# Second expert weights issued from GpSimd's own DMA queue instead of SyncE's

### What does this kernel compute?

```python
def moe_ffn(h, router_w, router_b, w1, b1, w2, b2):
    B, S, D = h.shape                      # 1, 256, 1024
    t = h.reshape(B * S, D)
    logits = (t @ router_w + router_b).astype(jnp.float32)
    top_v, top_i = lax.top_k(logits, TOP_K)
    top_w = jax.nn.softmax(top_v, axis=-1)
    gate = jnp.sum(jax.nn.one_hot(top_i, N_EXPERTS, dtype=jnp.float32) * top_w[..., None], axis=1)
    gate = gate.astype(t.dtype)
    out = jnp.zeros_like(t)
    for e in range(N_EXPERTS):             # w1[e] is 1024 x 2048, w2[e] is 1024 x 1024
        hid = t @ w1[e] + b1[e]
        x_glu = jnp.minimum(hid[:, ::2], SWIGLU_LIMIT)
        x_lin = jnp.clip(hid[:, 1::2], -SWIGLU_LIMIT, SWIGLU_LIMIT)
        act = x_glu * jax.nn.sigmoid(SWIGLU_ALPHA * x_glu) * (x_lin + 1.0)
        out = out + gate[:, e:e + 1] * (act @ w2[e] + b2[e])
    return out.reshape(B, S, D)
```

### Which lines change?

SyncE now issues units 0 to 3 alone, in the order of the experts, each when its slot is free. GpSimd, behind its few vector operations, issues units 4 and 5 on its own queue: unit 4 of expert E when `o_half` of E-1 has been reached, unit 5 at `o_full` of E-1. The lag of two experts, the switch at expert 24 and the four pieces of the last unit are gone, and with them the waits of `down` for pieces.

```diff
--- before.py
+++ after.py
@@ -51,7 +51,6 @@
 UNITS2 = 6
 W2_AT = 4
 TWICE = (0, 1, 2, 3)
-LAGGING = 24
 
 
 VEC = {}
@@ -251,7 +250,7 @@
  y_part decay_done sums_done D_ready k_sq rk_done tilde_done lg_ss lg_exp
  state_done y_sq ob_done mix_done router_ready x1_r x1_done sel_done gat_done scratch_free
  first_half P_ready PG_ready turned_full PG_full gather_full up_half h_full h_out bank6_out bank7_out x_ready t_ready
- pat_set pat_zero last0_in last1_in last2_in q_half rdiag_done a_step a_ready o_half o_full y_full y_left y_right""".split()
+ pat_set pat_zero q_half rdiag_done a_step a_ready o_half o_full y_full y_left y_right""".split()
 
 
 class Arena:
@@ -554,24 +553,11 @@
                                      (router_b, ins["router_b"].partition_broadcast(P)), (b2_sb[0:NE], ins["exp_b2"])):
                         sp.dma_start(dst, src).then_inc(s["small_in"], 16)
 
-            def reload(k, E, e, j):
-
-                ago = 2 if j in TWICE else 1
-                if j == W2_AT:
-                    sp.wait_ge(s["o_half"], E + 1)
-                elif j == W2_AT + 1:
-                    sp.wait_ge(s["o_full"], E + 1)
-                else:
-                    sp.wait_ge(s["h_full" if j % 2 else "up_half"], (E - ago) * 2 + (j // 2 + 1))
-                load(k, e, j)
-
-            def reload_expert(k, E, e, before, ago=1):
-                for j in (0, 1):
-                    reload(k, E, e, j)
-                for j in (W2_AT, W2_AT + 1):
-                    reload((k + ago) % 2, E - ago, before, j)
-                for j in (2, 3):
-                    reload(k, E, e, j)
+            def reload(k, E, e):
+
+                for j in range(W2_AT):
+                    sp.wait_ge(s["h_full" if j % 2 else "up_half"], (E - 2) * 2 + (j // 2 + 1))
+                    load(k, e, j)
 
             filled(sp, ("branch", BRANCHES[-2], KD - 2))
             load(0, 0, 1)
@@ -581,42 +567,19 @@
             sp.wait_ge(s["mix_done"], 8)
             load(1, 1, 0)
             load(1, 1, 1)
-            sp.wait_ge(s["first_half"], 1)
-            load(0, 0, W2_AT)
             filled(sp, ("out", 1, 1))
-            load(0, 0, W2_AT + 1)
             load(1, 1, 2)
             filled(sp, ("logits", 1))
             load(1, 1, 3)
-            for j in range(4):
-                reload(0, 2, 2, j)
-            reload(1, 3, 3, 0)
-            for j in (W2_AT, W2_AT + 1):
-                reload(1, 1, 1, j)
-            for j in range(1, 4):
-                reload(1, 3, 3, j)
-            with sp.Fori(2, LAGGING // 2) as i:
+            with sp.Fori(1, NE // 2) as i:
                 for k in range(2):
-                    reload_expert(k, i * 2 + k, i * 2 + k, i * 2 + (k - 2), 2)
-            for j in (W2_AT, W2_AT + 1):
-                reload(0, LAGGING - 2, LAGGING - 2, j)
-            with sp.Fori(LAGGING // 2, NE // 2) as i:
-                for k in range(2):
-                    reload_expert(k, i * 2 + k, i * 2 + k, i * 2 + (k - 1))
+                    reload(k, i * 2 + k, i * 2 + k)
             rounds = load_rounds(sp)
             with sp.If(rounds > 1):
                 with sp.Fori(1, rounds) as r:
-                    reload_expert(0, r * NE, 0, NE - 1)
-                    reload_expert(1, r * NE + 1, 1, 0)
-                    with sp.Fori(1, NE // 2) as i:
+                    with sp.Fori(0, NE // 2) as i:
                         for k in range(2):
-                            reload_expert(k, r * NE + i * 2 + k, i * 2 + k, i * 2 + (k - 1))
-            reload(1, rounds * NE - 1, NE - 1, W2_AT)
-            sp.wait_ge(s["o_full"], rounds * NE)
-            for c in range(4):
-                sp.dma_start(unit_slots[W2_AT + 1][1][:, c * D:(c + 1) * D],
-                             ins["experts"][NE - 1, W2_AT + 1][:, c * D:(c + 1) * D]
-                             ).then_inc(expert_in[W2_AT + 1][1] if c == 3 else s[f"last{c}_in"], 16)
+                            reload(k, r * NE + (i * 2 + k), i * 2 + k)
             for t in range(TT):
                 sp.wait_ge(s["y_left"], t + 1)
                 sp.wait_ge(s["y_right"], t + 1)
@@ -645,9 +608,35 @@
             eng.wait_ge(s["pat_set"], 1)
             eng.memset(pat.rearrange("p (a b) -> p a b", a=16)[:, :, 0:1], 0.0).then_inc(s["pat_zero"], 1)
             eng.memset(dE[:, :, 0:1], 0.0).then_inc(s["pat_zero"], 1)
+            def load(k, e, j):
+
+                eng.dma_start(unit_slots[j][k], ins["experts"][bass.ds(e, 1), j].rearrange("e p n -> (e p) n")
+                              ).then_inc(expert_in[j][k], 16)
+
+            def reload(k, E, e):
+
+                eng.wait_ge(s["o_half"], E + 1)
+                load(k, e, W2_AT)
+                eng.wait_ge(s["o_full"], E + 1)
+                load(k, e, W2_AT + 1)
+
+            eng.wait_ge(s["first_half"], 1)
+            load(0, 0, W2_AT)
             for t in range(TT):
                 b, used = BANK[("out", t, 1)]
                 inv_sqrt(bank_free[b], used + 1, rstd[:, 4 + t:5 + t], stat[:, 6 + t:7 + t], 1, s["x1_r"])
+            filled(eng, ("out", 1, 1))
+            load(0, 0, W2_AT + 1)
+            reload(1, 1, 1)
+            with eng.Fori(1, NE // 2) as i:
+                for k in range(2):
+                    reload(k, i * 2 + k, i * 2 + k)
+            rounds = load_rounds(eng)
+            with eng.If(rounds > 1):
+                with eng.Fori(1, rounds) as r:
+                    with eng.Fori(0, NE // 2) as i:
+                        for k in range(2):
+                            reload(k, r * NE + (i * 2 + k), i * 2 + k)
 
 
         @block.vector
@@ -2041,21 +2030,15 @@
                     last = turn(psum[:, 7, t * P:(t + 1) * P], PG[:, t].rearrange("p k n -> p (k n)"))
                 last.then_inc(s["PG_full"], 1)
 
-            def down(E, it, k, bank7, final=False):
+            def down(E, it, k, bank7):
 
                 pe.wait_ge(s["bank7_out"], bank7)
                 for part in range(2):
                     j = W2_AT + part
-                    pieces = final and part == 1
-                    if not pieces:
-                        pe.wait_ge(expert_in[j][k], E * 16 + 16)
+                    pe.wait_ge(expert_in[j][k], E * 16 + 16)
                     pe.wait_ge(s["a_ready"], E * 2 + (part + 2))
                     w = unit_slots[j][k].rearrange("p (c n) -> p c n", c=4)
                     for c in range(4):
-                        if pieces and c < 3:
-                            pe.wait_ge(s[f"last{c}_in"], 16)
-                        elif pieces:
-                            pe.wait_ge(expert_in[j][k], E * 16 + 16)
                         for h in range(2):
                             last = mm(psum[CAP * h:CAP * h + CAP, 7, :], act[:, 4 * part + c, :],
                                       w[:, c, h * 512:(h + 1) * 512], part == 0 and c == 0, part == 1 and c == 3)
@@ -2133,7 +2116,7 @@
                 second_of_pair(it - 1)
                 first_of_pair(it)
             turned(last * 2 + 1, 1, last * 5 + 5)
-            down(last * 2 + 1, last, 1, last * 5 + 5, True)
+            down(last * 2 + 1, last, 1, last * 5 + 5)
             scatter(last * 5 + 6, s["y_full"])
```

### Where does the old version spend its time?

The page is one execution under the profiler, slowest core; times in us unless marked ns, Lnnn a source line. Parts: engine busy times, 40 slices in busy tenths (PEclk is TensorE's granted clock), DMA queues, the critical chain, the costliest instruction groups (busy, mean ns, idle before and its releaser), DMA issues.

```text
span 1342.9 us, 18856 instructions
## 1 busy us (share of the span) xinstructions
PE 1277.1 (95%) x7750; PEld 639.9 (48%) x7750; DVE 402.8 (30%) x973; ACT 169.4 (13%) x394; POOL 14.5 (1%) x16
## 2 busy tenths in 40 slices
PE   7999999999999999998989989898998999999897
PEld 4558888887865344342433434243342443434332
DVE  3334577322334222222222212222221222232212
ACT  0103444331101000000000000000000000000000
POOL 0200000000000000000000000000000000000000
PEclk9999999999999999999989999998999999999999
DMA  9541113103768999999999999999999999999997
GB/s 365 220 175 63 63 63 126 65 4 127 307 275 340 422 426 427 428 426 428 428 428 426 428 428 428 428 427 428 428 427 428 427 428 426 428 427 428 426 427 292
DMA packets 34218, 456.29 MB, mean 340 GB/s; under 512 B 4190, under 2 KB 4574, under 8 KB 6782
## 3 DMA queue, kind: packets, MB, share of 16 engines
q1 hardware_dynamic: 34174, 455.64, 81.2%
HBM read 454.58 MB, written 1.05 MB: 339 GB/s over the span
## 4 chain that ended last, share of the span: by engine, by line
PE 75%; DMA 23%; DVE 1%; issue 1%; ACT 0%; SPq 0%; DVEq 0%
PE banks L1440 71%; DMA arena<-experts 22%; PE banks L1443 3%; DVE arena L1132 1%; DMA arena<-weights 1%; SPq L523 0%; ACT arena L1231 0%; DVE arena L1115 0%; SPq L511 0%; DVE arena L1203 0%; DVE arena L1211 0%; ACT arena L1416 0%; ACT arena L1369 0%; ACT arena L1374 0%; SPq L514 0%
## 5 line engine op out<-in xcount | busy, mean ns | idle before, releaser
L1440 PE MATMUL banks<-arena 128*64 128x512 f32 (+10 forms) x7214 | 1211.3, 440 | 52.4 <-DMA arena<-experts 38.5
L1440 PEld LDWEIGHTS banks<-arena 128*64 128x64 f32 (+4 forms) x7214 | 582.1, 153 | 618.9 <-issue 588.4
L1203 DVE COPY arena<-banks 128x512 f32<-128x512 f32 x32 | 22.1, 691 | 366.5 <-PE banks L1440 366.5
L1169 DVE TENSOR_TENSOR arena<-banks,arena 128x512 f32<-128x512 f32 x64 | 44.1, 689 | 206.1 <-PE banks L1443 206.1
L1418 ACT ACTIVATE arena<-arena 128x256 f32<-128x256 f32 x64 | 26.6, 416 | 571.1 <-DVE arena L1173 571.1
L1443 PEld LDWEIGHTS banks<-arena 128*128 128x128 f32 (+2 forms) x536 | 59.6, 140 | 79.0 <-issue 69.5
L1443 PE MATMUL banks<-arena 128*128 128x128 f32 (+2 forms) x536 | 86.7, 286 | 9.1 <-DMA arena<-vec 5.7
L1416 ACT COPY arena<-banks 128x512 f32<-128x512 f32 x64 | 37.5, 586 | 267.2 <-PE banks L1440 267.2
L1132 DVE TENSOR_TENSOR arena<-banks,arena 128x512 f32<-128x512 f32 x32 | 22.1, 691 | 97.6 <-PE banks L1440 97.6
L1177 DVE SCALAR_TENSOR_TENSOR arena<-arena 128x256 f32<-128x256 f32 x64 | 27.3, 426 | 17.9 <-ACT arena L1418 17.9
L1180 DVE SCALAR_TENSOR_TENSOR arena<-arena 128x256 f32<-128x256 f32 x64 | 27.3, 426 | 2.2
(11 more groups left out here) (167 smaller groups left out, 250.5 us busy)
## 6 DMA issues: line engine op xcount, KB each, us to landing
arena<-experts SPq DMA_DIRECT2D x191, 2048.0 KB, 24.5
arena<-weights SPq DMA_DIRECT2D x21, 2048.0 KB, 8.1
arena<-weights SPq DMA_DIRECT2D x2, 1024.0 KB, 9.7
arena<-experts SPq DMA_DIRECT2D x4, 512.0 KB, 13.5
arena<-x SPq DMA_DIRECT2D x2, 512.0 KB, 5.1
arena<-mem SPq DMA_DIRECT2D x1, 1024.0 KB, 14.4
arena<-x SPq DMA_DIRECT2D x1, 1024.0 KB, 17.4
out<-arena SPq DMA_DIRECT2D x2, 512.0 KB, 2.9
```

The source lines that it names most:

```text
L1169: eng.tensor_tensor(hb.rearrange("p (g c n) -> p g c n", g=2, c=4), psum[:, 6, :].rearrange("p (c g n) -> p g c n", g=2, c=4), bc(bias, 3, ...
L1203: eng.tensor_copy(osb, psum[:, 7, :]).then_inc(s["bank7_out"], 1)
L1440: return pe.matmul(o, lhsT, rhs, start=start, stop=stop, skip_group_check=True)
```

### How fast was the old version?

| | us |
|---|---|
| median of 3 runs | 1341.84 (1341.76 to 1347.83) |
| the profiled execution | 1344.82 |
| its span | 1342.9 |
| TensorE busy | 1277.1 (95%) |
| VectorE busy | 402.8 (30%) |
| ScalarE busy | 169.4 (13%) |
| GpSimd busy | 14.5 (1%) |
| TensorE, line 1440, idle until experts' weights landed | 38.5 |
| experts' loads: 191 of 2048 KB, median from issue to landing | 24.5 |

### Faster or slower?

Change in run time: +0.23%.

| | before | after |
|---|---|---|
| median of 20 runs, us | 1343.91 (1340.83 to 1348.51) | 1347.3 (1344.72 to 1349.91) |
| ratio, 95% interval | | 1.0023 (1.0015 to 1.0032) |
| profiled execution, us | 1344.82 | 1349.91 |
| its span, us | 1342.9 | 1348.1 |

The kernel became slower by 0.23%, 3.1 us (the two medians lie 3.4 us apart): small, and the interval excludes no change.

The account below looks back on a forecast made before the run. The prediction took the DMA engines to bound the expert stage: 1341.8 us before, plus 6 for the landing order at the end, plus 2 for a possible second-queue cost, forecast as 1350 us, range 1341 to 1370.

Parts of the forecast that it names:

- The expert stage is bound by the DMA engines, so the bulk stays as it is: Expert stage, 440 to 1320 us: engines already full at 427 to 428 GB/s, so some 880 us should stay unchanged.
- At the end the order of landing costs time: Last experts: expert 30's second weights land earlier, only four units follow the one used at 1302.46, not six; 6 us later.
- The size of that term, 6 us, and the unit it hung on: Last experts: the unit used at 1302.46 (expert 31's second) lands 2 x 4.9 us later; TensorE ends 6 us later.
- 2 us more for the cost of a second queue: Saturated expert stage: 2 us added for a possible cost of a second queue, which no profile row prices.
- Giving up the four pieces costs at most a microsecond: Last load of the kernel: no longer in four pieces, it lies off the path to the end or costs a microsecond.
- Two interleaved queues might move more than 427 GB/s: Over 880 us: 1.5% more bandwidth would give 13 us back, about 1335 us in all; faster was given 0.11.
- the predicted 1312.2 and 1341.9: Trace times in us: expert 31's second unit lands near 1312.2, and TensorE ends at 1341.9, 6 us later than before.

### Why was the prediction right in direction and too high in size?

The main cause of the measured 3.1 us is the order in which the last experts' units land: the transfers end no later, but TensorE has more work left behind them. Its last down product ends 5.4 us behind the last transfer before and 8.8 us behind it after, 3.4 us more. Counted from the first load of an expert's weights, the transfers themselves end 0.7 us earlier, which leaves the 2.7 us by which the two traces differ over that stretch. Two kernels place the loss. With GpSimd's queue used only for experts 23 to 31 the kernel was slower by a ratio of 1.0036 (1.0019 to 1.0052). With it used only for experts 0 to 22 the ratio was 1.001 (0.9999 to 1.002), and the stretch from the first expert load to the end of the last down product differed by 0.1 us from the kernel before, in one trace of each. A third kernel had a single queue, reordered so that expert 30's second weights came ahead of expert 31's first; its ratio was 1.0044 (1.003 to 1.0058). So order can cost this much without a second queue, though there the transfers also ended 3.9 us later, as for a time no slot was free for the DMA engines to fill.

- **The expert stage is bound by the DMA engines, so the bulk stays as it is: right.** From 450 to 1300 us the engines moved 427 GB/s before and 428 GB/s after (single stretches of the kernel before 426 to 429), though a third of the units went through another queue. The Trainium skill, DMA: Bandwidth & Descriptors, section "Issuing engines are not separate DMA queues", says that DMAs of different issuing engines run on the same 16 DMA engines and interleave; the trace agrees, by these two rates.
- **At the end the order of landing costs time: right, and the main cause.** Behind each of the last units TensorE has a given amount of work left. A unit that lands later than in the order of use, with fewer transfers behind it, pushes the end out even though no byte is added.
- **The size of that term, 6 us, and the unit it hung on: wrong.** The prediction let the second weights of expert 30 land well ahead of use, with TensorE waiting for unit 1 of expert 31, used 9.8 us later than before; less the 3.8 us of waits saved behind it, that made 6. In the kernel after, TensorE took that unit without a wait (1311.31). Counted from the first expert load it was used 6.3 us later than before, and from there to the end of the last down product it was 29.8 us against 33.4, 3.6 us less: 2.7 us remain. So the delay of that unit was the term that was too big, and it was no wait for that unit. TensorE was late because it had waited 3.56 us for unit 1 of expert 30 (to 1285.23), a first weight as the prediction had it, but one expert earlier, and because the mean granted clock was 0.66 over the next 5 us: 64 matmuls took 15.66 us where they had taken 13.96. The prediction had no term for these 1.7 us. How much would be left if the clock had stayed up is open, since then the slot of unit 5 of expert 30 would also have come free earlier; no run separates the two.

  The second weights did not land well ahead either. TensorE waited 0.66 us for unit 5 of expert 30, issued at 1298.11 and landed at 1318.93. The reason is that a queue of its own is no right of way. The DMA queues (packets, MB, share) of the kernel after from 1295.5 to 1318.5 us show it:

```profile
q1 hardware_dynamic: 383, 5.59, 57.4%
q0 software_dynamic: 288, 4.19, 43.0%
```

  The two second-weight units of expert 30, 4.19 MB, get 43% of the engines while both queues are full, so the later one takes 20.8 us and comes 0.66 us late. The same loss can be counted from it. From its landing to the end of the transfers it is 13.4 us (to 1332.3), against 18.3 us before (1312.2 to 1330.5): 4.9 us less, the time of one unit. Of these 4.9 us, 1.5 are won back, as TensorE goes from that unit to the end of the last down product in 22.0 us and not in 23.5: before, it still had to wait 1.26 us for the next unit. That leaves the 3.4 us by which TensorE ends further behind the transfers. The Trainium skill, DMA: Bandwidth & Descriptors, section "Queues, rings and completion order", says that each DMA engine goes round the queues that have work for it; the trace agrees as far as 43 to 57 is near to even.
- **2 us more for the cost of a second queue: wrong, no such cost shows.** With 46 of the 64 second-weight transfers on GpSimd's queue and the end restored, the rate was 427 GB/s and the stretch from the first expert load to the last down product 974.43 us, against 974.55. The timed ratio was 1.001 (0.9999 to 1.002), so a cost of up to 0.2% (2.7 us) is ruled out only by the traces, one of each.
- **Giving up the four pieces costs at most a microsecond: right.** The kernel before with the last unit whole had a ratio of 1.0006 (0.9996 to 1.0015), which allows 2 us by timing alone; in its trace the stretch from the first expert load to the end of the last down product was 0.4 us shorter. TensorE reaches that unit 3.5 us into its last down product; the transfers have ended by then.
- **Two interleaved queues might move more than 427 GB/s: did not come about.** 428 GB/s is no gain.

The forecast of 1350 us was for a loss of 8 us; the measured one is 3.1 us. It lies below half a per cent, an outcome that was given 0.32, against 0.57 for a larger loss. Direction and general cause were right, the unit that TensorE waits for was not, and both terms of the sum were too big. That 1350 lies only 2.7 us above the measured 1347.3 is partly luck: the sum started from 1341.8, a median of three runs, and the median of twenty is 1343.91. It is luck too that the predicted 1312.2 and 1341.9 look like the 1311.31 and 1341.1 of the trace after: 2.5 us of the latter arose ahead of the first expert load, where the kernels do the same.

### What carries over to other kernels?

In this kernel the DMA engines were full, and a second issuing queue changed only who landed first. In such a stage look at the last tiles and count the transfers behind each one that the compute engine waits for. Here loads in the order of use were best, and one queue kept that order by itself, while the second queue got 43% of the engines for whatever it held. Look further back than the last wait as well: the last one was 0.66 us, and what had made TensorE late was a wait of 3.56 us some 34 us ahead of it, with a slower clock behind. To find out where a small loss sits, cut the change in two by time (one form for the bulk, the other for the end) and measure an interval between two events inside the trace instead of the whole span.

### What did the runs show of the hardware that was not expected?

- A wait of a few microseconds cost TensorE part of its clock. In the kernel after, behind a wait of 3.56 us ending at 1285.23, the mean granted clock of the next 5 us was 0.66, part of it at the level of 1.2 GHz and part at 2.4; with the second queue for experts 23 to 31 alone, a wait of 2.54 us was followed by the same slow 15.66 us for 64 matmuls. Both lie on the path to the end, 1.7 us each. In the kernel before, three waits of 1.25 to 1.33 us near the end left the clock at 1.00. In the single-queue kernel with the second weights ahead, behind a wait of 9.6 us the clock was 0.50, 1.2 GHz, and 16 matmuls took 6.47 us instead of 3.66, 2.8 us more, which together with the later end of its transfers is why its trace shows 7.5 us and not the 6 expected (the timed ratio of 1.0044 is 5.9 us).
- A second queue in a saturated stage showed no cost in bandwidth: with units of 2 MiB, 427 GB/s with one queue, 428 GB/s with two. VectorE was busy for 198 of those 850 us meanwhile, and GpSimd's DMA instructions took 0.53 us each.
- The time that a kernel takes to the first expert load differed by up to 6.7 us between profiled executions of kernels that are alike up to there (357.14 to 363.87 us), which is more than the effect studied.
